# Two interleaved attention head pairs with early copied stick scores in a 29,442-instruction kernel

### What does this kernel compute?

```python
def _stick_breaking_block(q_blk, t0, k, v):
    ...
    earlier = s_idx[None, :] < t_idx[:, None]
    z = jnp.einsum('bhqd,bhkd->bhqk', q_blk, k) * (q_blk.shape[-1] ** -0.5)
    log_fail = jnp.where(earlier, jax.nn.log_sigmoid(-z), 0.0)
    log_stick = lax.cumsum(log_fail, axis=3, reverse=True) - log_fail
    w = jnp.where(earlier, jnp.exp(jax.nn.log_sigmoid(z) + log_stick), 0.0)
    return jnp.einsum('bhqk,bhkd->bhqd', w, v)

def _causal_softmax_block(q_blk, t0, k, v):
    ...
    z = jnp.einsum('bhqd,bhkd->bhqk', q_blk, k) * (q_blk.shape[-1] ** -0.5)
    p = jax.nn.softmax(jnp.where(visible, z, -jnp.inf), axis=-1)
    return jnp.einsum('bhqk,bhkd->bhqd', p, v)

def _attention_layer(x, ...):
    ...                                   # o_sb from the stick heads, o_mla from the latent heads
    merged = jnp.concatenate([_from_heads(o_sb), _from_heads(o_mla)], axis=-1)
    return x + merged.astype(x.dtype) @ w_out
```

### What was edited?

The stick scores of all four pairs are made before the rounds, as soon as the queries and keys that they need are projected (queries and keys of the first two pairs come first), and ScalarE copies them to SBUF. Both score rings give way to one of four banks. The tiles of a pair exist twice or four times, in part in slots 0 and 1 of the weights. Two pairs are worked on at a time, stage by stage. The value projections come between the pairs' sums, transposes and scores. The mask on the weights goes from VectorE to GpSimd. The filler products go. Two signals are raised by a semaphore instruction of VectorE, where a small memset carried them. The first weights of the dense layer are loaded in another order, two of them when the slots are free again, after the last stick and the last latent product. The first of the output projection's products wait for the latent outputs one by one.

```diff
         flat_q = wq_up[:, :, :].rearrange("p a b -> p (a b)")
-        pair_of = lambda x: x.rearrange("p (h c) -> p h c", h=2)
-        sp_, la = pair_of(flat_q[:, 0:6 * P]), pair_of(flat_q[:, 6 * P:12 * P])
-        lf = pair_of(wkv_up[:, 0:6 * P])
-        wT = pair_of(kh[:, :, :, :].rearrange("p t h c -> p (t h c)")[:, 0:6 * P])
-        mz, mp = pair_of(xn[:, 0, 0:6 * P]), pair_of(xn[:, 1, 0:6 * P])
-        pTt = pair_of(lat[:, :, :].rearrange("p a b -> p (a b)")[:, 0:6 * P])
+        pair_of = lambda x: x[:, 0:6 * P].rearrange("p (h c) -> p h c", h=2)
+        sz = [pair_of(flat0[:, hp * 6 * P:hp * 6 * P + 6 * P]) for hp in range(HP)]
+        soft_ = [pair_of(flat1[:, hp * 6 * P:hp * 6 * P + 6 * P]) for hp in range(HP)]
+        fail = [pair_of(wkv_up[:, :]), pair_of(flat_q)]
+        mz = [pair_of(xn[:, 0, :]), pair_of(flat_q[:, 6 * P:12 * P])]
+        mp = [pair_of(xn[:, 1, :]), pair_of(kh[:, :, :, :].rearrange("p t h c -> p (t h c)"))]
+        pTt = [pair_of(lat[:, :, :].rearrange("p a b -> p (a b)")), pair_of(flat1)]
+        norms = [st[:, 32:48], flat0[:, 24 * P:24 * P + 16]]
@@ the ring of four banks for products that ScalarE empties, and the rings for scores @@
 ...
+        SQK = (0, 2, 1, 3)
         S_ = Ring(psum[4:8], s_filled, s_emptied, [
 ...
-            + [("lat", 2), ("sqk", 4), ("sv0", 1), ("headsT", 8), ("sv1", 1)]
-            + [("pair", 4 * HP)]
+            + [("lat", 2)] + [(f"sqk{j}", 1) for j in SQK] + [("headsT", 8), ("sv0", 1), ("turned0", 2), ("turned1", 2), ("sv1", 1)]
+            + [("stick0", 1), ("latent0", 1), ("stick1", 1), ("latent1", 1), ("turned2", 2), ("turned3", 2)]
+            + [("stick2", 1), ("stick3", 1), ("latent2", 1), ("latent3", 1)]
...
-        sticks = Ring(psum[0:2], stick_filled, stick_emptied, [(f"{n}{p}", 2) for p in range(HP) for n in ("z", "sums")])
-        latents = Ring(psum[2:4], latent_filled, latent_emptied, [(f"s{p}", 2) for p in range(HP)])
+        sticks = Ring(psum[0:4], stick_filled, stick_emptied, [(f"z{p}", 2) for p in range(HP)])
+        scores = Ring(psum[0:4], score_filled, score_emptied,
+                      [(n, 2) for n in ("sums0", "s0", "sums1", "s1", "sums2", "sums3", "s2", "s3")])
@@ queue of loads @@
-            whole("f0_0", fg[0], s_filled, S_.at["sqk"] + 4)
-            whole("f0_1", fu[0])
-            whole("f0_2", fd[0])
+            whole("f0_2", fd[0], s_filled, S_.at["sqk3"] + 1)
+            whole("f0_0", fg[0], s_filled, S_.at["stick3"] + 1)
+            whole("f0_1", fu[0], s_filled, S_.at["latent3"] + 1)
@@ TensorE @@
+            def project(o, w, t, c, n, late=None):
 
                 for k in range(KT):
+                    if late is not None and k >= 4:
+                        S_.landed(pe, S_.at[f"{late}{k - 4}"])
                     last = mm(o, hT[:, k, t * P:t * P + P], w[:, k, c:c + n], k == 0, k == KT - 1)
...
+            def stick_sums(hp):
+
+                pe.wait_ge(fails, hp + 1)
+                lf = blocks(fail[hp % 2])
+                b = scores.claim(pe, scores.at[f"sums{hp}"])
+                mm(b[:, :].rearrange("p (h e c) -> p h e c", h=2, e=2), cst("after"),
+                   lf[:, :, 0::2, :]).then_inc(scores.filled, 1)
+                b = scores.claim(pe, scores.at[f"sums{hp}"] + 1)
+                middle = b[:, 0:T].rearrange("p (h c) -> p h c", h=2)
+                mm(middle, cst("after"), lf[:, :, 1, :], True, False)
+                mm(middle, cst("ones"), lf[:, :, 2, :], False, True).then_inc(scores.filled, 1)
+
...
+            def turn_pair(hp):
+
+                pe.wait_ge(p_ready, hp + 1)
+                for k in range(2):
+                    b = S_.claim(pe, S_.at[f"turned{hp}"] + k)
+                    for i in range(3):
+                        last = nc.tensor.transpose(b[:, i * P:i * P + P], mp[hp % 2][:, k, i * P:i * P + P], ident)
+                    last.then_inc(S_.filled, 1)
+
+            def stick_out(hp):
+
+                b = S_.claim(pe, S_.at[f"stick{hp}"])
+                pe.wait_ge(w_ready, hp + 1)
+                weighted(b, hp, lambda i, h: sV[:, i, h * 64:h * 64 + 64], sz[hp])
+
+            def latent_out(hp):
+
+                b = S_.claim(pe, S_.at[f"latent{hp}"])
+                S_.landed(pe, S_.at[f"turned{hp}"] + 1)
+                weighted(b, hp, lambda i, h: mV[:, i, h, :], pTt[hp % 2])
+
...
+            stick_project(2)
+            b = S_.claim(pe, S_.at["sqk1"])
+            stick_product(b, 1, 0)
+            S_.landed(pe, S_.at["sqk2"])
             V.landed(pe, V.at["kv_up"] + 3)
             stick_scores(0)
-            values(0)
+            stick_scores(1)
+            stick_product(b, 1, 1).then_inc(S_.filled, 1)
+            stick_project(3)
+            S_.landed(pe, S_.at["sqk3"])
+            stick_scores(2)
+            stick_scores(3)
             pe.wait_ge(heads_ready, 1)
             for i, src in enumerate((qh, kh)):
                 for j in range(4):
...
                             last = nc.tensor.transpose(b[0:MQK, k * T + t * P:k * T + t * P + P],
                                                        src[:, t, 2 * j + k, :], ident)
                     last.then_inc(S_.filled, 1)
+            sticks.landed(pe, sticks.at["z2"] + 1)
+            stick_sums(0)
             S_.landed(pe, S_.at["headsT"] + 7)
+            sticks.landed(pe, sticks.at["z3"] + 1)
             latent_scores(0)
+            stick_sums(1)
+            latent_scores(1)
+            values(0)
+            stick_sums(2)
+            stick_sums(3)
+            turn_pair(0)
+            latent_scores(2)
+            latent_scores(3)
+            turn_pair(1)
             values(1)
             S_.landed(pe, S_.at["sv1"])
-            blocks = lambda x: x.rearrange("p h (b c) -> p h b c", b=3)
-            for hp in range(HP):
-
-                pe.wait_ge(fails, hp + 1)
...
-                keep_busy(S_.claim(pe, pair_item("turned0", hp)), 1 if hp + 1 < HP else 4)
-                if hp + 1 < HP:
-                    stick_scores(hp + 1)
-                    latent_scores(hp + 1)
-                pe.wait_ge(p_ready, hp + 1)
...
-                b = S_.claim(pe, pair_item("stick", hp))
-                keep_busy(b, 3)
-                pe.wait_ge(w_ready, hp + 1)
-                weighted(b, lambda i, h: sV[:, i, h * 64:h * 64 + 64], wT)
-                S_.landed(pe, pair_item("turned1", hp))
-                weighted(S_.claim(pe, pair_item("latent", hp)), lambda i, h: mV[:, i, h, :], pTt)
-            S_.landed(pe, pair_item("latent", HP - 1))
-            sticks.landed(pe, sticks.total - 1)
-            latents.landed(pe, latents.total - 1)
-            out_proj(("p0", "p1"), "wout2", "dffn")
+            for hp in range(2):
+                stick_out(hp)
+                latent_out(hp)
+            turn_pair(2)
+            turn_pair(3)
+            stick_out(2)
+            stick_out(3)
+            latent_out(2)
+            latent_out(3)
+            scores.landed(pe, scores.total - 1)
+            S_.landed(pe, S_.at["stick3"])
+            out_proj(("p0", "p1"), "wout2", "dffn", "latent")
@@ ScalarE @@
-            def soft(hp):
+            def stick_copied(hp):
 
                 for k in range(2):
                     b = sticks.take(act, sticks.at[f"z{hp}"] + k)
-                    own(f(sp_[:, k, :], b[:, 0:3 * P], ACT.Abs))
+                    f(sz[hp][:, k, :], b[:, 0:3 * P], ACT.Copy).then_inc(sticks.emptied, 1)
+
+            def decayed(pairs):
+
+                for hp in pairs:
+                    sticks.landed(act, sticks.at[f"z{hp}"] + 1)
+                    own(f(soft_[hp], sz[hp], ACT.Abs))
                 own.settle()
-                own(f(sp_, sp_, ACT.Exp, scale=-1.0))
+                for hp in pairs:
+                    own(f(soft_[hp], soft_[hp], ACT.Exp, scale=-1.0))
+
+            def logs(pairs):
+
                 own.settle()
-                f(sp_, sp_, ACT.Ln, bias=1.0).then_inc(z_soft, 1)
+                for hp in pairs:
+                    f(soft_[hp], soft_[hp], ACT.Ln, bias=1.0).then_inc(z_soft, 1)
...
+            def stick_weights(hp):
+
+                act.wait_ge(w_arg, hp + 1)
+                f(sz[hp], sz[hp], ACT.Exp).then_inc(w_exp, 1)
+
+            def turned_copied(hp):
+
+                for k in range(2):
+                    empty(S_.at[f"turned{hp}"] + k, (pTt[hp % 2][:, k, :], lambda b: b[:, 0:3 * P], 1.0))
+
+            def out_copied(kind, hp):
+
+                empty(S_.at[f"{kind}{hp}"], (hT[:, (4 if kind == "latent" else 0) + hp, :], lambda b: b[:, 0:T], 1.0))
+
             stick_projected(0)
+            stick_projected(2)
+            root("heads", stt[:, 4:8, :], stt[:, 0:4, :])
+            stick_copied(0)
+            stick_copied(1)
             stick_projected(1)
-            root("heads", stt[:, 4:8, :], stt[:, 0:4, :])
-            stick_projected(2)
+            decayed((0, 1))
             stick_projected(3)
-            soft(0)
```

(206 more changed lines are left out.)

4 lines of the change are left out of this document (1 added, 3 removed).

### What does the profiler show before the change?

The page is one execution under the profiler, slowest core; times in us unless marked ns, Lnnn a source line. Parts: engine busy times, 40 slices in busy tenths (PEclk is TensorE's granted clock), DMA queues, the critical chain, the costliest instruction groups (busy, mean ns, idle before and its releaser), DMA issues.

```text
span 2091.4 us, 29442 instructions
## 1 busy us (share of the span) xinstructions
PE 1886.4 (90%) x12776; PEld 967.3 (46%) x12776; DVE 751.2 (36%) x1465; ACT 296.6 (14%) x528; POOL 52.1 (2%) x34
## 2 busy tenths in 40 slices
PE   7998987666667889999999999999999999999998
PEld 4787642222222256577767664343343333333332
DVE  3586543333233356444658641011111211121112
ACT  2244121111111115311010020000000000000000
POOL 0027000000000000000000000000000000000000
PEclk9999998888787899999999999999999999999999
DMA  6301399999999942053435009999999999999997
GB/s 232 131 7 44 147 382 431 430 431 430 430 431 431 424 196 121 0 215 152 170 152 201 1 27 430 431 431 431 430 431 431 428 425 426 430 430 429 427 431 305
DMA packets 51573, 646.43 MB, mean 309 GB/s; under 512 B 8272, under 2 KB 10576, under 8 KB 12656
## 3 DMA queue, kind: packets, MB, share of 16 engines
q1 hardware_dynamic: 51440, 644.48, 73.2%
HBM read 643.41 MB, written 1.05 MB: 308 GB/s over the span
## 4 chain that ended last, share of the span: by engine, by line
PE 79%; DMA 11%; DVE 4%; issue 3%; ACT 1%; SPq 0%; DVEq 0%; ACTq 0%
PE low L907 39%; PE high L907 37%; DMA slot<-in_moe_w_up 11%; PE low L1641 1%; DVE hact L2631 1%; PE high L1172 1%; PE low L921 0%; DVE xn L2631 0%; DVE sg L2631 0%; DVE MQ L2631 0%; DVE hT L2631 0%; DMA x_sb<-in_x 0%; PE low L1758 0%; DVE x_sb L2638 0%; ACT xn L2173 0%
## 5 line engine op out<-in xcount | busy, mean ns | idle before, releaser
L907 PE MATMUL low<-slot,xgh 128*64 128x512 f32 x1120 | 256.8, 601 | 8.1 <-DMA slot<-in_moe_w_up 7.0
L907 PE MATMUL high<-slot,hTs 128*64 128x512 f32 (+2 forms) x1232 | 253.5, 596 | 0.6 <-DVE hTs L3272 0.6
L907 PE MATMUL high<-slot,xgT 128*32 128x512 f32 (+1 forms) x1520 | 219.6, 630 | 31.7 <-issue 19.2
L907 PE MATMUL low<-hT,slot 128*128 128x256 f32 (+1 forms) x1008 | 209.9, 370 | 1.0 <-DVE hT L2631 1.0
L907 PE MATMUL low<-slot,xgT 128*32 128x512 f32 (+2 forms) x848 | 175.6, 681 | 33.9 <-issue 22.1
L907 PEld LDWEIGHTS low<-hT,slot 128*128 128x128 f32 x1008 | 183.9, 190 | 27.8 <-issue 3.3
L907 PEld LDWEIGHTS high<-slot,hTs 128*64 128x64 f32 (+2 forms) x1232 | 80.4, 132 | 166.4 <-issue 166.4
L907 PEld LDWEIGHTS high<-slot,xgT 128*32 128x32 f32 (+1 forms) x1520 | 68.3, 122 | 180.8 <-issue 176.4
L907 PEld LDWEIGHTS low<-slot,xgh 128*64 128x64 f32 x1120 | 77.2, 137 | 151.8 <-issue 145.3
L907 PEld LDWEIGHTS low<-slot,xgT 128*32 128x32 f32 (+2 forms) x848 | 56.7, 141 | 142.6 <-issue 136.9
L3272 DVE COPY hTs<-low 128x256 f32<-128x256 f32 x35 | 14.9, 424 | 258.1 <-PE low L1641 258.1
(11 more groups left out here) (465 smaller groups left out, 1880.6 us busy)
## 6 DMA issues: line engine op xcount, KB each, us to landing
slot<-in_moe_w_down SPq DMA_DIRECT2D x88, 2048.0 KB, 18.5
slot<-in_moe_w_up SPq DMA_DIRECT2D x88, 2048.0 KB, 18.0
slot<-in_moe_w_gate SPq DMA_DIRECT2D x88, 2048.0 KB, 15.4
slot<-in_dffn_w_gate SPq DMA_DIRECT2D x7, 2048.0 KB, 7.4
slot<-in_dffn_w_up SPq DMA_DIRECT2D x7, 2048.0 KB, 11.9
slot<-in_dffn_w_down SPq DMA_DIRECT2D x7, 2048.0 KB, 7.4
slot<-in_w_in_tiles SPq DMA_DIRECT2D x6, 2048.0 KB, 8.5
slot<-in_att_w_in SPq DMA_DIRECT2D x3, 2048.0 KB, 14.7
```

Of the source, the lines that this page charges most:

```text
L907: return nc.tensor.matmul(o, l, r, start=start, stop=stop)
```

### How long did it take before?

| what | value |
|---|---|
| time, median of 3 runs | 2094.28 us (2091.13 to 2097.05) |
| profiled execution, its own time | 2093.18 us |
| its span in the profile | 2091.4 us |
| mean granted TensorE clock | 0.958 of full speed |
| busy: TensorE, VectorE, ScalarE, GpSimd | 1886.4, 751.2, 296.6, 52.1 us |
| chain that ended last | TensorE 79%, DMA 11%, VectorE 4%, issue 3%, ScalarE 1% |

### What did the forecast say?

The prediction took a chain from engine to engine to bound the head rounds. TensorE's floor allowed 18 us of gain; 7 us of idling left 11, so 2094.3 - 11 = 2083 us, between 2077 and 2090.

### Did it help?

Change in run time: -0.69%.

| what | before | after |
|---|---|---|
| time, median | 2093.95 us (2091.13 to 2097.05, 4 runs) | 2079.99 us (2078.09 to 2080.92, 4 runs) |
| profiled execution | 2093.18 us, span 2091.4 us | 2078.09 us, span 2076.2 us |
| mean granted TensorE clock | 0.958 | 0.957 |
| table loads of ScalarE, whole kernel | 41, 52.6 us | 37, 47.5 us |

The ratio of after to before is 0.9931, with a 95% interval of 0.9919 to 0.9942: faster by 14.0 us.

What follows compares the result with a forecast made beforehand.

Steps and rivals of the forecast that it cites:

- A chain from engine to engine bounds the rounds, not one engine: Head rounds, 799 to 860 us: bound by a chain passing between engines; one round starts every 10.1 us.
- The floor for the output projection's start is 842 us, by TensorE's 63.8 us of needed work from 778 us on: From 778 us TensorE has 63.8 us of work left; output projection starts at about 842 at best, gaining 18 us.
- TensorE idles for 7 us, so the gain is 11 us: In the new head order TensorE idles 7 us in all; the output projection starts near 849, 11 us earlier.
- The wait for ScalarE at the turned heads: Near 805 us TensorE idles about 4 us where the turned heads wait for ScalarE's logs and copies.
- VectorE loses the mask and keeps about 31 us of other work after 803 us: In the heads VectorE drops the weight mask; its other work, about 31 us after 803, nearly fills the stretch.
- About five of ScalarE's table loads go, some 6 us: In the head rounds pairs share tables, so of 10 ScalarE table loads about five go, some 6 us.
- The gain reaches the end: After the heads, late weight loads have the output projection's 20.87 us to land, so the 11 us gain stays.
- The way to the other side, half the clock without filler: Interleaved heads: TensorE waits without filler, clock halves some 20 us, giving back 10 us and more; near 2097 us; slower 0.07.

### Why the prediction held, and which of its steps were off

The main cause of the measured gain of 14.0 us (2093.95 to 2079.99 us) is that TensorE has other needed work while a pair's chain is on VectorE and ScalarE. Before, one pair's chain followed the other, in rounds of 10.1 us, and what TensorE did in the waits was filler. In the changed kernel the stage from the first stick projection to the output projection takes 67.2 us where it took 81.6, and TensorE's time without needed work behind the stick projections (799 us to the start of the output projection) fell from 18.2 us (8.7 idle, 9.5 filler) to 4.1. Put together from the runs, each against its own runs of before:

| order of the heads | time against before | step |
|---|---|---|
| early copied scores, one pair at a time, filler kept | -3.2 us | -3.2 |
| two pairs interleaved, masks on GpSimd, value projections early, some filler | -8.6 us | -5.4 |
| value projections between the pairs, no filler (the change) | -14.0 us | -5.4 |
| the change with the masks on VectorE | -16.6 us | -2.7 (-2.2 in the profiled stage) |

The steps are in this order only; another order would share them out otherwise. Each step behind the first is uncertain by about 4 us (intervals of 0.1 to 0.2% on either side of each time), so how the gain divides is rough, while the whole is not. The second step also moves the masks to GpSimd, which the last one takes back, and changes the filler. Not tested alone are the new order of the weight loads, the signals by a semaphore instruction, and the output projection's waiting for the latent outputs one by one. The output projection and what follows it kept their durations; the handover of 0.46 us ahead of it in the chain of before is gone.

*A chain from engine to engine bounds the rounds, not one engine:* right. With the filler products, 9.5 us of TensorE's busy time, taken out of the kernel before and nothing else changed, it took 2093.66 us against 2093.51, and a round still took 10.1 us.

*The floor for the output projection's start is 842 us, by TensorE's 63.8 us of needed work from 778 us on:* right. In the changed kernel the stage of 67.2 us holds about 4.1 us of idle time, so 63.1 us of work; with the masks on VectorE it is down to 65.0 us.

*TensorE idles for 7 us, so the gain is 11 us:* this term was too large. It idled for 4.1 us (42.91 busy of 47). The wait for ScalarE at the turned heads was put at 4 us and was 1.4: TensorE turned the heads' first half (802.2 to 804.2 us) while ScalarE still worked on logarithms and copies, and waited only before the second. The 3 us make up the difference between 2083 forecast and 2080 measured.

*VectorE loses the mask and keeps about 31 us of other work after 803 us:* half wrong. It was busy for 30.98 us from 803 to 846 us, but 2.8 of these were growth, so the other work was about 28 us, and losing the mask gained nothing. The mask's 0.69 us per pair left VectorE, but beside a mask on GpSimd three entries of its timeline grew from 0.96, 0.69 and 1.03 to 2.03, 1.77 and 1.70 us, together 2.8 us, as much as the four masks took there, and all three lie on the chain of waits. The forecast named GpSimd only as something that TensorE may have to wait for, not as a brake on VectorE. With the masks on VectorE, in its gaps behind the last maxima, the kernel took 2076.9 us.

*About five of ScalarE's table loads go, some 6 us:* four went (41 to 37 in the whole kernel), 5.1 us. In the stretch itself the count fell from 10 to 5, but one of the five only moved ahead of it, to 795 us. The prediction did not count this in its sum, rightly: of these loads one was on the chain of waits before, at the first pair, and one still is, at 800.67 us.

*The gain reaches the end:* right. The output projection started 15.0 us earlier in the profiled execution (0.6 of it from ahead of the stage), and the span was 15.2 us shorter. The late weight loads cost nothing that shows: the output projection took 20.80 us for 20.87.

*The way to the other side, half the clock without filler:* it did not come in the changed kernel (1.00 in the whole stage), but it is real, and near. With one pair at a time, early scores and no filler the clock fell in each round and the kernel took 2096.1 us; with filler it took 2091.1. With two pairs interleaved but the value projections early, it fell behind one wait of 4.7 us and the kernel took 2088.0 us. What sets the changed kernel apart from the last one is the value projections in the waits, 7 us of products each; that they hold the clock is a reading of these two runs.

Still open is how the value projections' part divides between order and clock. With them early and 8 filler products in the wait that this opens, the median was 2085.6 us, 5.4 us short of the full gain, but the profiled execution lost the clock at a later wait.

### What carries over to other kernels?

Where stages with a chain over several engines run one after another, sum each engine's needed work, leave filler out, and take the busiest engine's sum as the floor: it told here within 4 us what interleaving could reach. Keep long products that nobody waits for (here the value projections) for the waits of TensorE; here they replaced the filler, and the clock stayed up. An instruction moved to an idle engine is not free if its neighbour shares something with it: look at the durations of the neighbour's instructions in the timeline, not only at its busy sum, and time the kernel with the instruction on either engine.

### What did the runs show of the hardware?

VectorE instructions with two inputs in SBUF took 2.03 us (128x768), 1.77 us (128x512) and 1.10 us (128x256) when a mask was already running on GpSimd, and 0.95, 0.69 and 0.43 us when GpSimd did nothing. The other way round it was the mask that was longer: begun beside such an instruction of VectorE it took 1.44 to 1.78 us, otherwise 1.26 or 1.27 us. The same mask took 0.69 us on VectorE, so moving all four took off VectorE no more than it added to its other instructions (2.8 us each). The Trainium skill, "GPSIMD Engine Reference", 1. Specifications, says that GpSimd's SBUF interfaces are shared with VectorE, with contention for VectorE instructions that have two SBUF inputs. By that rule, the trace agrees: all three are of this kind, and a group of masking instructions with one input in PSUM took 1.28 us beside a GpSimd mask, as it did without one.

With two pairs interleaved, the value projections early and no filler, the granted clock fell to 0.50 of full speed (1.2 GHz of 2.4) from 830 to 835 us, after TensorE had been busy for 0.89 of the 5 us before, and two groups of six products took 3.78 and 3.19 us that take 1.89 and 1.99 in the changed kernel. It was back at 1.00 from 840 us on, after TensorE had been busy for 4.41 and 5.00 of the 5 us stretches from 830 on. In the kernel before without filler it stayed at 1.00 with TensorE busy for 3.1 to 3.4 of each 5 us in the rounds, and for 2.68 from 850 to 855. With early scores, one pair at a time and no filler, it was between 0.74 and 0.92 in the stretches from 825 to 855 us, with TensorE busy for 1.7 to 1.85 of 5 us in every second one. The Trainium skill, "TensorE: Matmul & The Clock Gate", Part 1, says that the throttled state is the default and activity releases it. The trace agrees, in the fall behind the wait and in the return behind the busy stretches.
